# Bias rows of a hybrid LRU, attention and expert block: spread over the partitions by VectorE's shuffle instead of by DMAs

### What does this kernel compute?

```python
xn = rmsnorm(h, norm_mix_g)                      # h: 512 tokens x 1024
proj = xn @ w_in + b_in                          # b_in: one value a column, the same for every token
lru_x, lru_g, q, k, v, g_lru, g_attn = split(proj)
y_lru = rglru_branch(lru_x, lru_g, ...)          # conv of 4 taps, two gates, a scan over time, gelu
q, k = rope(rmsnorm(q, q_norm_g)), rope(rmsnorm(k, k_norm_g))
y_attn = sliding_window_attention(q, k, v, sinks)
merged = sigmoid(g_lru) * (y_lru @ w_o_lru) + sigmoid(g_attn) * (y_attn @ w_o_attn)
h = h + merged @ w_out
h = h + peer_ffn(rmsnorm(h, norm_ffn_g), ...)    # 8 heads x 16 of 16384 experts for each token:
                                                 # one row of 4 KB of u_emb and one of v_emb for each
```

### Which lines change?

The DMA from HBM loads partitions 0, 32, 64 and 96 only. GpSimd zeroes `row` before it. Three shuffles of VectorE then copy, in place, the first partition of each quarter of 32 to the other 31: the columns of `kv` and `q`, of `lru_g` and `g_lru`, and of `g_attn` and the gains. The first stands before the token norm, the second before the first gate product and the third behind it. GpSimd's copy of the own tokens' x to `x_mine` now waits for the second `lru` tile, no longer for the second doubling.

```diff
--- before.py
+++ after.py
@@ -97,7 +97,7 @@
 
 X_PARTS = [slice(0, 1), slice(1, 2), slice(2, 4), slice(4, 6), slice(6, KB)]
 X_ENDS = {part.start: n for n, part in enumerate(X_PARTS)}
-ROW_STEPS = (8, 4, 2)
+QUADRANT = 32
 
 
 def columns(widths):
@@ -428,15 +428,14 @@
                     .then_inc(mat_made, 1)
             g.iota(matof("iota", TOPK), [[1, TOPK]], base=0, channel_multiplier=0,
                    allow_small_or_imprecise_dtypes=True).then_inc(mat_made, 1)
+            g.memset(row[:], 0.0).then_inc(mat_step, 1)
             for part in range(len(X_PARTS)):
                 pool.wait_ge(x_loaded[part], 16)
-            pool.dma_start(row[0::ROW_STEPS[0], :], rows[0::ROW_STEPS[0], :]).then_inc(row_loaded, 16)
-            for n, step in enumerate(ROW_STEPS):
-
-                pool.wait_ge(row_loaded, 16 * (n + 1))
-                if n == 1:
-                    nc.gpsimd.tensor_copy(x_mine[:], ib[:, :, T - OWN:T]).then_inc(mine_ready, 1)
-                pool.dma_start(row[step // 2::step, :], row[0::step, :]).then_inc(row_loaded, 16)
+            pool.wait_ge(mat_step, 3)
+            pool.dma_start(row[0::QUADRANT, :], rows[0::QUADRANT, :]).then_inc(row_loaded, 16)
+
+            pool.wait_ge(lru_done, 2)
+            nc.gpsimd.tensor_copy(x_mine[:], ib[:, :, T - OWN:T]).then_inc(mine_ready, 1)
 
             n_u = n_v = 0
             used_by = []
@@ -750,6 +749,14 @@
                 chain(v.tensor_tensor(tap_bias[:], tap_bias[:], vec[:, at:at + KB], ALU.add))
             chain(v.tensor_tensor(tap_bias[:], tap_bias[:], cols("b_x", KB), ALU.mult))
             v.tensor_tensor(tap_bias[:], tap_bias[:], cols("conv_b", KB), ALU.add)
+
+            def spread_rows(first, last):
+
+                at = row[:, ROW[first]:ROW[last] + 512 if last != "g_k" else N_ROW]
+                chain(v.stream_shuffle(at, at, [0] * QUADRANT))
+
+            dve.wait_ge(row_loaded, 16)
+            spread_rows("kv", "q")
             dve.wait_ge(sum_ready, 1)
             v.tensor_scalar(tok_rms[:], bank[STAT][:, 0:5], 1.0 / D, EPS, ALU.mult, ALU.add).then_inc(ms_ready, 1)
             dve.wait_ge(rms_ready, 1)
@@ -891,13 +898,14 @@
             raw(1)
             lower(2)
             taps(1)
+            spread_rows("lru_g", "g_lru")
             gate_product(0)
+            spread_rows("g_attn", "g_k")
 
             raw(2)
             lower(3)
             taps(2)
             gate_product(1)
-            dve.wait_ge(row_loaded, 16 * (len(ROW_STEPS) + 1))
             add_bias("kv", kv[:], of_near)
             dve.wait_ge(sum_read, READ["kv"])
             head_squares(kv[:, 0:KV], N_KV, 0)
```

### What did one profiled run look like?

How to read it: one execution, slowest core, us unless ns; L and a number is a source line. 1 busy time by engine, 2 the same in 40 slices (tenths; PEclk the granted TensorE clock), 3 DMA queues, 4 the chain that set the end, 5 groups by cost and what they waited for, 6 DMA issues and landing times.

```text
span 368.5 us, 3722 instructions; the slowest of 8 cores (363.8 to 368.5 us)
## 1 busy us (share of the span) xinstructions
PE 243.1 (66%) x1262; PEld 111.5 (30%) x1262; DVE 221.2 (60%) x515; ACT 106.6 (29%) x183; POOL 141.9 (38%) x142
## 2 busy tenths in 40 slices
PE   8999999999999899473923507308309137056095
PEld 3663655654734576252301101001002011011020
DVE  3778688877798437787068780279570650740730
ACT  4733696898599104212101100001100000000000
POOL 1001000000000002646477776575776665756630
PEclk9999999999999999857685957955957759759579
DMA  7999999999999999999999999999999999999991
GB/s 184 308 330 382 380 324 336 342 344 313 329 345 343 334 320 319 317 310 306 333 279 333 337 314 315 301 343 329 316 339 326 335 340 310 346 307 329 308 328 43
DMA packets 32052, 116.80 MB, mean 317 GB/s; under 512 B 3608, under 2 KB 3738, under 8 KB 31776
## 3 DMA queue, kind: packets, MB, share of 16 engines
q0 software_dynamic: 18624, 68.49, 57.0%
q1 hardware_dynamic: 13408, 48.06, 39.4%
HBM read 115.08 MB, written 0.26 MB: 313 GB/s over the span
## 4 chain that ended last, share of the span: by engine, by line
DMA 38%; PE 30%; issue 13%; POOL 11%; ACT 4%; DVE 3%; SPq 0%; POOLq 0%; DVEq 0%; ACTq 0%
DMA rows_in<-u_emb,expert 11%; DMA ring<-v_emb,expert 7%; PE bank L1208 7%; DMA rows_early<-v_emb,expert 6%; DMA ring<-u_emb,expert 6%; PE bank L1230 6%; POOL rows_in L465 5%; DMA rows_early<-u_emb,expert 4%; POOL ring L465 4%; PE bank L1184 3%; PE bank L1347 3%; DMA ib<-x_t 2%; PE bank L1219 2%; PE bank L1243 2%; PE bank L1419 1%
## 5 line engine op out<-in xcount | busy, mean ns | idle before, releaser
L465 POOL DMA_INDIRECT rows_in<-u_emb,expert x21 | 19.9, 949 | 116.3 <-DVE expert L1037 107.3
L1462 PE MATMUL bank<-ring,w_sel 128*64 128x512 f32 x100 | 30.7, 733 | 44.4 <-DVE w_sel L1139 27.4
L641 ACT ACTIVATE acts<-dots 128x8 f32<-128x8 f32 x8 | 1.7, 209 | 162.1 <-DVEq L1128 149.6
L1125 DVE CUSTOM_DVE_ANT_0 ring<-ring,x_wide 128x1024 f32<-128x1024 f32 x26 | 31.9, 1225 | 25.6 <-DMA ring<-u_emb,expert 23.1
L1125 DVE CUSTOM_DVE_ANT_0 rows_in<-rows_in,x_wide 128x1024 f32<-128x1024 f32 x21 | 25.2, 1224 | 29.1 <-DMA rows_in<-u_emb,expert 28.3
L1462 PE MATMUL bank<-rows_early,w_sel 128*64 128x512 f32 x64 | 19.0, 707 | 31.7 <-DVE w_sel L1139 29.1
L1462 PE MATMUL bank<-rows_in,w_sel 128*64 128x512 f32 x76 | 23.0, 707 | 18.3 <-issue 13.7
L465 POOL DMA_INDIRECT ring<-v_emb,expert x25 | 29.7, 1190 | 8.9 <-issue 8.6
L465 POOL DMA_INDIRECT ring<-u_emb,expert x26 | 25.1, 965 | 17.6 <-PE bank L1462 5.8
L1230 PE MATMUL bank<-ring,xg_near 128*64 128x512 f32 x128 | 29.2, 598 | 0.0
L1462 PEld LDWEIGHTS bank<-ring,w_sel 128*64 128x64 f32 x100 | 7.0, 164 | 68.1 <-DVE w_sel L1139 29.1
(11 more groups left out here) (275 smaller groups left out, 462.8 us busy)
## 6 DMA issues: line engine op xcount, KB each, us to landing
ring<-slabs SPq DMA_DIRECT2D x75, 512.0 KB, 17.4
rows_early<-slabs SPq DMA_DIRECT2D x8, 512.0 KB, 11.8
ib<-x_t SPq DMA_DIRECT2D x3, 512.0 KB, 8.6
keys<-sub_keys SPq DMA_DIRECT2D x1, 1024.0 KB, 11.0
row<-row POOLq DMA_DIRECT2D x1, 672.0 KB, 7.6
ib<-x_t SPq DMA_DIRECT2D x2, 256.0 KB, 5.2
gw<-gates_w SPq DMA_DIRECT2D x1, 512.0 KB, 20.1
rows_wide<-slabs SPq DMA_DIRECT2D x1, 512.0 KB, 9.2
```

The lines of the kernel that those rows point to most:

```text
L465: pool.indirect_dma_start(rows_of(i), None, (u_emb, v_emb)[table], bass.IndirectOffsetOnAxis(expert[:, r, GROUPS * h2 + g:GROUPS * h2 + g ...
L641: a(acts[:, batch % 2, :], dots[:, batch % 2, :], ACT.Gelu_apprx_tanh).then_inc(acts_ready, 1)
L1125: v.tensor_tensor_reduce(slot, slot, x_wide[:], 1.0, 0.0, ALU.mult, ALU.add, dots[:, batch % 2, g:g + 1]).then_inc(dot_done, 1)
L1462: last = mm(bank[OUT_BANK][OWN * h:OWN * (h + 1), :], w_sel[:, batch % 2, g, :], rows_of(i)[:, HALF * h:HALF * (h + 1)], start=(batch == 0 ...
```

### How long did it take before?

| what | value |
|---|---|
| median of 3 runs | 370.18 us (369.83 to 371.98) |
| profiled execution, its own time | 370.26 us |
| its span on the slowest core | 368.5 us |
| busy: PE, DVE, ACT, POOL | 243.1, 221.2, 106.6, 141.9 us |
| PE busy in each 10 us from 20 to 110 us | 10.00 us, granted clock 1.00 |
| DVE busy, 20 to 50 us | 7.10, 8.68, 7.78 us of each 10 |
| DMA moved | 116.80 MB, mean 317 GB/s |
| slab loads, issue to landing, median | 17.4 us (19.8 for those issued before 50 us) |
| the four DMAs that fill `row` | 168, 168, 336, 672 KB; 6.7 to 7.6 us to landing; issued from 14.7 to 36.4 us |
| last group of slab loads (16) | issued from 116.87 us on, over 18.13 us |
| first gather of the experts | 144.27 us |

### What did the forecast say?

PE bounds the front to about 100 us, the experts' gathers on the DMA engines the end from about 144 us. 370.2 - 3.5 + 0.1 = 366.8, with part of the saving lost to slab-queue waits: 367.2 us, range 364.9 to 370.5.

### What happened to the run time?

Change in run time: -0.24%.

The changed kernel takes 369.84 us (median of 22 runs, 368.5 to 371.05) beside 371.0 us for the kernel before (22 runs): ratio 0.9976, 95% interval 0.9965 to 0.9987, so 0.9 us faster (0.4 to 1.3). A second group of runs gave 0.9965 (0.9950 to 0.9980).

What follows compares the result with a forecast made beforehand.

Steps and rivals of the forecast that it cites:

- the saved DMA time of 3.5 us: Bias-row DMAs in the first 50 us: 3.65 us of engine time, four rows leave about 0.1, so about 3.5 us saved.
- weren't free beside a full HBM: Software queue, first 50 us: its packets moved bytes only about 15% faster than the slabs', so they cost engine time.
- the slab queue's waits for free places: Slab queue: part of the saved time may be lost waiting for free slots, so 366.8 us becomes 367.2.
- the front isn't lengthened by VectorE's added work: Front, to about 100 us: three shuffles fall into VectorE's gaps, leaving about 0.1 us of delay, hidden by PE's slab queue.
- the gathers decide the end: From about 144 us the experts' gathers set the end, DMA engines 0.96 busy, PE under a half.
- The rival by which saved engine time is worth nothing: Gathers limited by HBM and GpSimd's issuing, saved engine time worth nothing, shuffles delay: 371.2 us; no separate chance given.
- delay of VectorE's and ScalarE's chain: Part of the 371.2 us rival: shuffles, 3.2 us together, delay that chain at 100 to 121 us by about 1 us.

### Why the forecast of 367.2 us had the direction right and the size wrong

The forecast was 3.0 us faster; measured were 0.9 us in one group and 1.3 us in another (ratios 0.9976 and 0.9965).

**The step that failed: the saved DMA time of 3.5 us. The copies inside SBUF were priced by the share of DMA engine time that they held, and a byte of theirs really costs about half of what a byte from HBM does (0.4 to 0.6).** This is the main cause of the small gain: what was taken away was worth 2.0 to 2.7 us and not 3.5. The forecast took 7.3% of 50 us, 3.65 us, for the four DMAs that fill the bias rows, and argued that they weren't free beside a full HBM, since their packets moved bytes only 15% faster. Not free was right; the price was not. The engines are occupied from end to end, but with copies under way the slabs' packets go faster (0.166 us each in place of 0.172, mean of the cores). In the 22 us with the three doublings the engines moved 361 GB/s on the mean of the cores, without them 340; taking 1.17 MB of copies away let only 0.71 MB more of slabs through. Three sets of the copies put into the expert stage (3.61 MB) cost 4.9 us, 1.4 us a MB, and one set there cost 2.3 us, 1.9 us a MB, where 1.38 MB more from HBM at the same place cost 4.6 us, 3.3 us a MB. At these prices what the change removed, 1.20 MB of copies and 0.13 MB from HBM (four rows in place of sixteen), is worth 1.6 to 2.3 us and 0.4 us. The difference from 3.5 is 0.8 to 1.5 us of the some 2.4 by which 3.5 was above what was measured. Putting it back into the changed kernel (95% of the columns), in idle SBUF in the front, cost 2.3 us in one group and 1.9 in another.

**What took the other 1 us or so isn't shown. One candidate is the loss of the early lead.** The forecast took 0.4 us off for the slab queue's waits for free places. The changed kernel's useful stream was ahead by 0.74 MB at 50 us, 0.45 MB at 140 us and 0.38 MB at 190 us (beside the kernel before with only the zeroing added, same chip; 0.38 MB is 1.2 us at 320 GB/s; these two differ by 1.5 us in time). In the profiles of the kernel before and the changed kernel it shrank from 0.62 to 0.05 MB, with x landing 0.4 us later on the mean of the cores in the second of them; 0.05 MB would be 0.2 us, where 22 runs of each differ by 0.9 us. Both pairs show that some of the lead is lost; how much, they don't agree on. The places are freed by TensorE and VectorE at an unchanged pace: TensorE is 10.00 us busy of every 10 from 20 to 110 us (core 0, both kernels). The longest waits of the DMA queue for a place from 0 to 100 us, core 0 (us in all, times, longest us), the kernel before:

```profile
SPq L404 <- DVE w_lo L713: 24.3, 5, 7.4
SPq L404 <- PE bank L1230: 11.5, 15, 2.6
```

and the changed kernel:

```profile
SPq L404 <- DVE w_lo L712: 31.5, 6, 7.6
SPq L404 <- PE bank L1238: 13.1, 15, 2.6
```

They rose from 35.8 to 44.6 us, and all waits of that line from 38.0 to 45.5 us on the mean of the cores: slabs that land sooner mostly make the issue of the next ones wait longer. That this is how the lead shrinks is read from the traces; no run took these waits away.

The other candidate is a cost of the change itself. If the lead is lost on the way, then the removed DMAs put back at their old time should have cost no more than the 0.9 to 1.5 us that removing them brought; they cost 2.3 and 1.9 us (about 1.5 to 3.0 and 1.2 to 2.7), and that kernel was 0.31% and 0.22% over the kernel before (intervals from 0.13% and 0.04% on). But without the shuffles the changed kernel was no faster, and with the zeroing alone the kernel before was no slower (1.0004, 0.9990 to 1.0018). What of the 1 us is lost lead, what is a cost of the change that these two experiments didn't catch, and what is scatter stays open.

**Right: the front isn't lengthened by VectorE's added work.** Estimated were shuffles of 1.2, 1.2 and 0.8 us in gaps of 1.08, 1.86 and 0.89 us. They took 1.29, 1.33 and 0.88 us, the front took 104.03 us after and 104.04 before, and the kernel without shuffles was no faster (374.59 beside 374.16 us). The Trainium skill, "VectorE: DVE Perf Modes", The perf-mode tier table, gives a shuffle about 2400 ns for 2048 elements whatever the type. The 1.29 to 1.33 us for 1024 are near half of that, up to a tenth more.

**Right: the gathers decide the end and are bound by transfers.** 1.38 MB more from HBM in that stage cost 4.6 us. The rival by which saved engine time is worth nothing was half true: HBM sets most of the price, but copies beside it aren't free, and there was no delay of VectorE's and ScalarE's chain to go with it.

### What carries over to other kernels?

A DMA share of 1.00 says that the engines are occupied, not what a byte costs. Before pricing a DMA that stays inside SBUF by its share of engine time, compare the GB/s of a stretch with it and one without at the same share: if the rate rises while it runs, as here from 340 to 361, it costs only the bytes of the bound stream that it displaces. Take the mean of all cores: core 0 alone gave 0.48 displaced bytes for a byte copied, the mean 0.61. And bytes saved early, ahead of a ring whose places are freed by compute, may arrive at the end only in part: follow the useful bytes moved by a time, and what is left of the early stream when the late one starts, in more than one pair of profiles.

### What did the runs show of the hardware?

Copies inside SBUF beside a full stream of HBM reads displaced 0.6 of their bytes in the front (0.71 MB for 1.17 MB, mean of the cores), and in the expert stage they cost about half as much as bytes from HBM (1.4 to 1.9 us a MB against 3.3). With the DMA engines fully occupied the rate from 22 to 44 us was 334 to 341 GB/s on the slabs' HBM reads alone, 332 with 1.31 MB more from HBM, and 350 to 361 with copies among them; in the gathers it was 315 to 327 without copies and 355 with three sets of them (means of the eight cores). GpSimd's zeroing of 2688 columns took 2.33 us, and added alone to the kernel before it left the time where it was (ratio 1.0004, 0.9990 to 1.0018).
